# Long convolutions of a two-block model: a product and two butterflies move from GpSimd to VectorE

## The diff under test

VectorE makes all four real products and all closing butterflies. The product that was GpSimd's (`x = fb * kb`) stands third on VectorE, which then waits for its own result before it overwrites `fb`. The two butterflies stand first among the closing ones. The semaphores `f_g0` and `f_yg`, with all waits for them, are gone, and GpSimd only begins stores in this phase.

```diff
@@ load_k
             if n >= 2:
                 e.wait_ge(*f_g3.at(n - 1))
-                e.wait_ge(*f_g0.at(n - 1))
@@ forward_v
             e.wait_ge(*f_x.at(2 * n + a + 1))
-            if a == 0 and n >= 2:
-                e.wait_ge(*f_yg.at(2 * (n - 1)))
...
         e.tensor_tensor(pa, fa, ka, ALU.mult)
         e.tensor_tensor(pb, fa, kb, ALU.mult)
-        e.wait_ge(*f_g0.at(n + 1))
+        e.tensor_tensor(x[:], fb, kb, ALU.mult).then_inc(*dve.inc())
+        e.wait_ge(*dve.now())
         e.tensor_tensor(fb, fb, ka, ALU.mult).then_inc(*f_g3.inc())
...
             e.wait_ge(*b_mm.at(4 * (n // 2 - 1)))
+        e.tensor_tensor(Yv[:, 0], L[:, 0:4:2, :], L[:, 1:4:2, :], ALU.add)
+        e.tensor_tensor(Yv[:, 2], L[:, 0:4:2, :], L[:, 1:4:2, :], ALU.subtract)
         e.tensor_tensor(Yv[:, 1, 0], L[:, 4, :], L[:, 7, :], ALU.add)
...
-    def forward_pool(e, n):
-        x, L, f, k = cp[n % 2], lv[n % 2], zfr[n % 2], kr[n % 2]
-        e.wait_ge(*f_zf.at(n + 1))
-        e.wait_ge(*k_in[n % 2].landed(n // 2 + 1))
-        e.tensor_tensor(x[:], f[:, 4:8, :], k[:, 4:8, :], ALU.mult).then_inc(*f_g0.inc())
-        Yv = Yr[n // 2 % 2][:, n % 2].rearrange("p (r c) n -> p r c n", c=2)
-        e.wait_ge(*f_s.at(n + 1))
-        if n >= 4 and n % 2 == 0:
-            e.wait_ge(*b_mm.at(4 * (n // 2 - 1)))
-        e.tensor_tensor(Yv[:, 0], L[:, 0:4:2, :], L[:, 1:4:2, :], ALU.add).then_inc(*f_yg.inc())
-        e.tensor_tensor(Yv[:, 2], L[:, 0:4:2, :], L[:, 1:4:2, :], ALU.subtract).then_inc(*f_yg.inc())
@@ back_mm
         if c == 0:
-            e.wait_ge(*f_yg.at(4 * i + 4))
             e.wait_ge(*f_yv.at(2 * i + 2))
@@ gpsimd
-        steps(none, lambda n: forward_pool(e, n), lambda b: back_out(e, b))
+        steps(none, none, lambda b: back_out(e, b))
```

More of the change, by code:

```diff
@@ L952, in phase_conv @@
     f_mm, f_x, f_sub, f_zf = (P.sem(n) for n in ("fwd_mm", "fwd_x", "fwd_sub", "fwd_zf"))
-    f_g0, f_g3, f_pr, f_s, f_yg, f_yv = (P.sem(n) for n in ("pr_g0", "pr_g3", "pr_done", "pr_s", "y_pool", "y_dve"))
+    f_g3, f_pr, f_s, f_yv = (P.sem(n) for n in ("pr_g3", "pr_done", "pr_s", "y_dve"))
     b_sk, b_mm, b_add, b_z = (P.sem(n) for n in ("back_skip", "back_mm", "back_add", "back_z"))
```

## The computation

```python
def long_conv(z, k_fft):
    T = z.shape[1]
    Z = jnp.fft.rfft(z, n=2 * T, axis=1)
    return jnp.fft.irfft(Z * k_fft[None], n=2 * T, axis=1)[:, :T]

def hyena_mixer(u, short_w, k_fft, skip):
    ...
    z = v.astype(jnp.float32)
    for o, gate in enumerate((x1, x2)):
        z = gate.astype(jnp.float32) * (long_conv(z, k_fft[:, o]) + skip[o].astype(jnp.float32) * z)
    return z.astype(u.dtype)
```

## Baseline

| | |
|---|---|
| time, median of 3 runs | 4805.73 us (4792.28 to 4809.95) |
| profiled execution: its time | 4804.61 us |
| profiled execution: span | 4802.8 us |
| VectorE (DVE) busy | 2751.7 us, 57% |
| TensorE (PE) busy | 3828.5 us, 80% |
| ScalarE (ACT) busy | 1781.5 us, 37% |
| GpSimd (POOL) busy | 905.1 us, 19% |
| mean granted TensorE clock | 0.885 of full speed |

### One profiled run, no edit

How to read it: one execution, slowest core, us unless ns; L and a number is a source line. 1 busy time by engine, 2 the same in 40 slices (tenths; PEclk the granted TensorE clock), 3 DMA queues, 4 the chain that set the end, 5 groups by cost and what they waited for, 6 DMA issues and landing times. The chain is left out here.

```text
span 4802.8 us, 52739 instructions
## 1 busy us (share of the span) xinstructions
PE 3828.5 (80%) x20726; PEld 3316.4 (69%) x20726; DVE 2751.7 (57%) x3777; ACT 1781.5 (37%) x2391; POOL 905.1 (19%) x587
## 2 busy tenths in 40 slices
PE   6998676667999685999759986887985999756677
PEld 5787565556888584998648885675975988634466
DVE  5454399437777418566267776524544035578844
ACT  4122111325667303555137665424433222222222
POOL 2333222011111001000111110120102322234311
PEclk8998788788999796999879998897797999877789
DMA  4232312446999422000459998220034222243351
GB/s 135 95 110 92 137 66 70 143 162 239 350 346 349 154 73 50 10 10 19 170 186 352 352 346 279 70 78 14 19 127 118 92 86 88 66 144 104 107 197 40
DMA packets 358750, 677.59 MB, mean 141 GB/s; under 512 B 57767, under 2 KB 205479, under 8 KB 353384
## 3 DMA queue, kind: packets, MB, share of 16 engines
q1 hardware_dynamic: 329176, 565.41, 34.2%
q0 software_dynamic: 29328, 108.81, 6.8%
HBM read 551.59 MB, written 122.55 MB: 140 GB/s over the span
## 5 line engine op out<-in xcount | busy, mean ns | idle before, releaser
L1652 DVE TENSOR_TENSOR w_lo<-w_raw,w_hi 128x1536 fp32r<-128x1536 f32 (+1 forms) x344 | 643.3, 1905 | 204.3 <-ACT w_hi L1646 203.8
L1646 ACT ACTIVATE w_hi<-w_raw 128x1536 fp32r<-128x1536 f32 (+1 forms) x352 | 563.9, 1606 | 276.3 <-DMA w_raw<-in_exp_w_up 112.3
L185 PE MATMUL ps<-uT_hi,w_hi 128*128 128x512 f32 (+1 forms) x976 | 392.0, 402 | 20.3 <-POOL w_lo L370 17.8
L186 PE MATMUL ps<-uT_lo,w_hi 128*128 128x512 f32 (+1 forms) x976 | 385.0, 394 | 0.0
L187 PE MATMUL ps<-uT_hi,w_lo 128*128 128x512 f32 (+1 forms) x976 | 384.7, 394 | 0.0
L185 PE MATMUL ps<-w_hi,xT_hi 128*128 128x384 f32 x1024 | 350.7, 342 | 24.8 <-DVE xT_lo L1784 14.0
L187 PE MATMUL ps<-w_hi,xT_lo 128*128 128x384 f32 x1024 | 343.7, 336 | 0.0
L186 PE MATMUL ps<-w_lo,xT_hi 128*128 128x384 f32 x1024 | 343.7, 336 | 0.0
L185 PE MATMUL ps<-w_hi,uT_hi 128*128 128x256 f32 (+1 forms) x1024 | 295.1, 288 | 33.1 <-POOL w_lo L370 26.4
L185 PE MATMUL ps<-w_hi,y_hi 128*128 128x512 f32 x640 | 253.2, 396 | 79.1 <-DVE w_lo L370 79.1
L187 PE MATMUL ps<-w_hi,uT_lo 128*128 128x256 f32 (+1 forms) x1024 | 294.9, 288 | 0.0
(11 more groups left out here) (460 smaller groups left out, 8964.3 us busy)
## 6 DMA issues: line engine op xcount, KB each, us to landing
w_raw<-in_exp_w_gate SPq DMA_DIRECT2D x128, 768.0 KB, 7.8
w_raw<-in_exp_w_up SPq DMA_DIRECT2D x128, 768.0 KB, 6.2
w_raw<-in_exp_w_down SPq DMA_DIRECT2D x96, 1024.0 KB, 12.4
w_raw<-in_ssd_w_in SPq DMA_DIRECT2D x21, 1024.0 KB, 5.5
rows<-csD SPq DMA_DIRECT2D x8, 2048.0 KB, 14.2
KD<-kst POOLq DMA_DIRECT2D x12, 1024.0 KB, 4.2
K<-KD SPq DMA_DIRECT2D x12, 1024.0 KB, 4.8
y_raw<-yD SPq DMA_DIRECT2D x24, 512.0 KB, 9.0
```

The source lines that it names most:

```text
L185: e.matmul(out, a.hi, b.hi, start=start, stop=False)
L186: e.matmul(out, a.hi, b.lo, start=False, stop=False)
L1646: e.activation(wsp[n % NSPLIT].hi[:, 0:w], raw[n % NRAW][:, 0:w], ACT.Copy).then_inc(*w_hi.inc())
L1652: e.tensor_tensor(o.lo[:, 0:w], raw[n % NRAW][:, 0:w], o.hi[:, 0:w].bitcast(F32), ALU.subtract).then_inc(*done.inc())
```

## A guess before measuring

The prediction took VectorE to bound the long convolutions, some 280 of 4,803 us. Product and butterflies, -0.93 us each, made -1.86 us a step; 12 steps made -22 us, giving 4783.5 us, range 4772 to 4797.

## Timing with the edit

Run time stayed within half a per cent, down by 0.44%.

| | before | after |
|---|---|---|
| time, median | 4801.41 us (12 runs, 4783.63 to 4809.95) | 4784.44 us (12 runs, 4760.46 to 4790.73) |
| ratio | 1 | 0.9956, 95% interval 0.9938 to 0.9974 |
| span of the profiled execution | 4802.8 us | 4785.4 us |
| convolution phase in it | 307.67 us | 285.63 us |
| VectorE (DVE) busy | 2751.7 us | 2727.6 us |

What follows compares the result with a forecast made beforehand.

Steps and rivals of the forecast that it cites:

- VectorE bounds the phase: Long convolutions: VectorE is the bound, busy 156.07 of 158.00 us in a middle stretch; time off GpSimd itself is worth nothing.
- TensorE stays off the path: Long convolutions: TensorE would need 109 of some 145 us; first and last steps, where VectorE waits for it, hardly change.
- The product, -0.93 us a step: Each forward step: VectorE's second product falls from 3.31 to 1.14 us, -2.17; the moved product costs about 1.24 with its wait.
- The butterflies, -0.93 us a step: Each forward step: two VectorE butterflies fall by 1.07 us each, -2.13; two moved ones cost 0.60 each, +1.20.
- The slow operations stall through GpSimd and are not slow by themselves: Forward steps: VectorE's 3.38 us product and 1.49 us butterflies are slowed by GpSimd's work; the same shapes elsewhere take 1.22 and 0.42.
- The strongest way to the other side: Rival: operations slow through their operands, nothing given back, each forward step gains 2.44 us, about 4835 us; no chance of its own.
- within 0.5%: Whole kernel's time: change within 0.5% had chance 0.54, faster by over 0.5% 0.42, slower 0.04; forecast gain 0.46%.

## Review

### Why the prediction was right

The main cause of the gain is that GpSimd's arithmetic made VectorE, the engine that bounds the phase, stand still for longer than VectorE needs to do that arithmetic itself. The convolution phase has 12 forward steps, and in each GpSimd made one product and two butterflies. With these simply left out, and all waits kept, the phase fell from 307.67 to 256.49 us: 51.2 us of standing still. Doing the work on VectorE put 29.1 us back. The difference is the 22.0 us by which the phase became shorter, to 285.63 us.

- **VectorE bounds the phase: right.** The prediction took this from its 156.07 busy us in a stretch of 158.00. After the change it was busy for 152.69 of 155.00 us; over the whole phase it was busy for 22.3 us less, and the phase was 22.0 us shorter. With GpSimd's three operations left out both fell by 51.2 us. A kernel's mean of 57% busy hides this; the stretch shows it.
- **TensorE stays off the path: right.** The prediction said 109 of 145 us, or 75%; after the change TensorE was busy for 114.68 of 155.00 us in the middle of the phase, 74%. VectorE's waits for matmuls of the back steps came to 9.4 us in the phase, 8.9 before, nearly all in the last steps.
- **The product, -0.93 us a step (the stall goes, the moved product comes): right.** The stretch from VectorE's second product to the product that overwrites its operand went from 3.31 to 2.39 us with one more product in it. The moved product, with the wait behind it, took 666.25 to 667.50, 1.25 us, where the forecast had 1.24. With the product alone moved the phase was 10.5 us shorter, where 11.2 was the sum of 12 steps.
- **The butterflies, -0.93 us a step: right.** Four butterflies in 3.48 us became six in 2.55. With the butterflies alone moved the phase was 10.6 us shorter, again beside 11.2.
- **The slow operations stall through GpSimd and are not slow by themselves: right, and shown.** The strongest way to the other side was that the 3.38 us of the second product came from its operands, which would have made the kernel 29 us slower. The same product with the same operands took 1.22 us after the change. When GpSimd did operations of the old sizes on tiles that nobody else uses, with nobody waiting for them, VectorE's product took 2.92 us and the phase 46.0 us more than after the change. So neither shared tiles nor semaphores are the cause.
- **What the stall needs: left open by the prediction.** A fill by GpSimd (`memset`), which reads nothing, left VectorE's products at 1.22 us; a GpSimd product beside VectorE's scaled additions, which have one operand in PSUM, added 1.0 us to the whole phase. In these runs VectorE was stalled only where both of its operands lay in SBUF and GpSimd read SBUF too. The Trainium skill, "SBUF — State Buffer", section "Who interferes with whom", says the same: an instruction of VectorE with two SBUF inputs contends with one of GpSimd that reads SBUF, and not with one that only writes. The runs agree: VectorE's product took 2.92 us beside a GpSimd product and 1.22 beside a fill, and its scaled addition 1.14 us in the mean beside a GpSimd product, against 1.13 without one. A 128x512 subtraction of VectorE took 0.68 us beside a GpSimd product where one operand lay in PSUM, and 1.76 beside a GpSimd addition where both lay in SBUF.
- **The time: 4783.5 us forecast, 4784.44 measured.** That the total hit within 1 us is luck: two differences cancelled. The forecast took 22 us off 4805.73 us, the median of three runs; with 12 runs the kernel before has 4801.41, 4.3 us less, and the medians are 17.0 us apart instead of 22. What was well founded is the gain: 22.0 us in the phase, and a ratio of 0.9956 (0.9938 to 0.9974) where 0.9954 was forecast. So the change came out within 0.5%, which had the chance of 0.54, and the bound of 0.995 lies inside the interval.

### What to carry to other kernels

When a second engine shares the elementwise work, compare the bounding engine's mean time for one shape with and without the helper beside it, and set the difference against what the helper's work would take on the bounding engine itself. Here a product took 3.38 instead of 1.22 us, a stall of 2.16 for a helper's product that the bounding engine does in 1.22; two butterflies took 1.49 instead of 0.42 us each, 2.1 in both, for work that it does in 1.2. That pointed, before any run, to a helper that cost more than it saved. In these runs GpSimd's work was cheap for VectorE beside operations of VectorE that read PSUM, or where GpSimd only fills; a GpSimd product that nobody used cost VectorE under 0.1 us a step in such a place instead of 1.7. Whether useful work of this kernel could stand there was not tried. A gain of half a per cent is better read from the stretch that changed than from the whole time, when an untouched phase alone differs by 16 us from one execution to another.

### What the runs showed of the hardware

Where both engines read SBUF, VectorE with two operands there, the exclusion goes both ways and whole operations at a time. The clearest trace is that of the kernel after the change in which GpSimd besides made a product and two butterflies a step on tiles of its own. The first product of VectorE, already running when GpSimd's came at 683.29 us, kept its 1.22 us, and GpSimd's record of 2.93 us holds that wait: beside an operation with an operand in PSUM the same one took 1.89. VectorE's next operation then waited to the end of GpSimd's and took one undisturbed time more: issued at 684.39, GpSimd done at 686.22, itself done at 687.31 us. The Trainium skill, "SBUF — State Buffer", section "SBUF: two separate sides", calls this an exclusive lock and not a split of bandwidth; the trace agrees, since VectorE's product ended 1.09 us after GpSimd's, and an undisturbed one needs 1.14 from start to start: it ran at full speed once GpSimd had ended. The ends of GpSimd's operations are rough in such a trace; VectorE's undisturbed products repeat within 0.01 us. The stall is longer beside the longer operation of GpSimd: 2.17 us beside one with two different operands, recorded with 3.39 us, and 1.70 beside one with a single tile as both, recorded with 2.84.

The stall is recorded as busy time of the operation that waits, 3.38 us of "busy" with 0.0 us idle before it, and not as a wait. So the 156.07 us of 158.00 for which VectorE was busy in the middle of the phase before held the stalls, and only the mean beside that of the same shape elsewhere gave them away.
